# A hybrid attention and DeltaNet block on eight cores: x loaded ahead of w_ada, its norm applied by diagonal products, its low halves on VectorE, and a fifth load slot

### Which function is being tuned?

```python
cond = silu(c)
mod = cond @ w_ada + b_ada            # 2048 x 12288
sh_m, sc_m, ga_m, sh_f, sc_f, ga_f = split(mod, 6)
h = rms_norm(x, norm_mix_pre) * (1 + sc_m) + sh_m
y = hybrid_mixer(h, w_in, ...)        # 8 softmax heads with forget gates, 8 gated DeltaNet heads
x = x + ga_m * rms_norm(y, norm_mix_post)
h = rms_norm(x, norm_ffn_pre) * (1 + sc_f) + sh_f
y = conv_ffn(h, w_up, ..., w_down)
x = x + ga_f * rms_norm(y, norm_ffn_post)
```

### What does the change do?

- SP now loads the constants in two pieces: `ident`, `ones` and the small columns first, the masks (`cst_masks`) behind the seventh load. Then `b_ada`, `c`, the four loads of x, and only then `MIX_LOADS`.
- The norm's factor isn't applied to x. ScalarE takes the root per block (`x_root`), VectorE the reciprocal and ident times it (`x_diag`, 128x128), and `turn_x` becomes a product of x with that diagonal, which turns and scales at once. ScalarE copies the banks as before, now between the squares.
- `x_lo` moves from GpSimd to VectorE, into `A_ORDER`; within a quarter the order is shift, shift, x_lo, lo, shift, x_lo, shift, x_lo, ada, x_lo, lo, ada, lo.
- `vec`'s other columns are copied behind `ada` 0 instead of `ada` 4; five small GpSimd loads wait for `x_root`.
- Slot 9 stays in use for ten loads after the stage. `MIX_SLOT` follows from the new order: `ada` 8, 9, 10 and 11 are now the first loads of slots 7, 8, 9 and 10, and `ada` 12 follows `ada` 7 in slot 0. The list of loads is the same.

```diff
@@ -98,12 +96,12 @@
-A_ORDER = [("ada", n) for n in range(8)]
+A_ORDER = [("diag", 1), ("ada", 0), ("diag", 2), ("ada", 1), ("diag", 3)] + [("ada", n) for n in range(2, 8)]
 for _q in range(4):
-    A_ORDER += [("mods", _q), ("shift", 4 * _q), ("lo", 3 * _q), ("shift", 4 * _q + 1)]
     _next = [("ada", n) for n in range(8 * _q + 8, 8 * _q + 16)] if _q < 3 else []
-    A_ORDER += _next[:1] + [("shift", 4 * _q + 2), ("lo", 3 * _q + 1), ("shift", 4 * _q + 3)]
-    A_ORDER += _next[1:2] + [("lo", 3 * _q + 2)] + _next[2:]
+    A_ORDER += [("mods", _q), ("shift", 4 * _q), ("shift", 4 * _q + 1), ("x_lo", 4 * _q), ("lo", 3 * _q)]
+    A_ORDER += [("shift", 4 * _q + 2), ("x_lo", 4 * _q + 1), ("shift", 4 * _q + 3), ("x_lo", 4 * _q + 2)]
+    A_ORDER += _next[:1] + [("x_lo", 4 * _q + 3), ("lo", 3 * _q + 1)] + _next[1:2] + [("lo", 3 * _q + 2)] + _next[2:]
@@ -149,11 +147,11 @@
         continue
-    _free = (0, 1, 2, 7, 8, 9, 10) if _at < N_PHASE_A else (0, 1, 2, 10) if _at < N_KV_SLOT_END else (0, 1, 2)
+    _free = (0, 1, 2, 7, 8, 9, 10) if _at < N_PHASE_A else (0, 1, 2, 9, 10) if _at < N_PHASE_A + 10 else (0, 1, 2, 10) if _at < N_KV_SLOT_END else (0, 1, 2)
     _last = {s: max([a for a in range(_at) if MIX_SLOT[a] == s], default=-1) for s in _free}
...
         MIX_SLOT.append(min(_free, key=lambda s: freed(_last[s]) if _last[s] >= 0 else 7.5))
-    elif _at < N_PHASE_A + 4:
+    elif _at < N_PHASE_A + 5:
         MIX_SLOT.append(min((s for s in _free if _last[s] < N_PHASE_A), key=lambda s: freed(_last[s])))
@@ -329,15 +327,21 @@
+        x_diag = [fq[:, b * P:(b + 1) * P] for b in range(4)]
+
+        def xn_at(b, k4):
+
+            return xnT[:, :].rearrange("p (k t) -> p k t", k=KB)[:, 4 * k4:4 * k4 + 4, b * P:(b + 1) * P]
+
...
-            x_in0 x_in1 x_in2 x_in3 cleared vec_t vec_ready cond_ready x_scaled xt_done xn_ready
+            x_in0 x_in1 x_in2 x_in3 cleared vec_t vec_ready cond_ready x_root x_diag xt_done xn_ready
@@ -524,14 +528,18 @@
-            sp.dma_start(cst[:, :], consts).then_inc(S["cst_in"], 16)
+            sp.dma_start(cst[:, 0:C_INC], consts[:, 0:C_INC]).then_inc(S["cst_in"], 16)
             sp.wait_ge(S["cleared"], 1)
...
                 .then_inc(S["rows_in1"], 16)
+            for b in range(4):
+                sp.dma_start(x_tok[b], xw[b * P:(b + 1) * P, :]).then_inc(S[f"x_in{b}"], 16)
             for at in range(len(MIX_LOADS)):
                 mix_load(at)
+                if at == N_RAW + N_EARLY - 1:
+                    sp.dma_start(cst[:, C_INC:N_CONST], consts[:, C_INC:N_CONST]).then_inc(S["cst_masks"], 16)
@@ -655,12 +663,15 @@
             def turn_x(b):
-                pe.wait_ge(S["x_scaled"], b + 1)
+                pe.wait_ge(S["x_diag"], b + 1)
                 for k4 in range(4):
...
                         pe.wait_ge(S["xn_ready"], idx - 1)
-                    turn(G[2 + idx % 2], x_tok[b][:, k4 * 512:(k4 + 1) * 512]).then_inc(S["xt_done"], 1)
+                    for h in range(GRP):
+                        last = mm(G[2 + idx % 2][:, h * P:(h + 1) * P], x_tok[b][:, (4 * k4 + h) * P:(4 * k4 + h + 1) * P],
+                                  x_diag[b], start=True, stop=True)
+                    last.then_inc(S["xt_done"], 1)
@@ -1081,28 +1093,28 @@
-            for b in range(4):
-                act.dma_start(x_tok[b], xw[b * P:(b + 1) * P, :]).then_inc(S[f"x_in{b}"], 16)
             act.wait_ge(S["vec_ready"], 1)
...
             act.wait_ge(S["cleared"], 2)
+
+            def x_copies(b):
+
+                for k4 in range(4):
+                    act.wait_ge(S["xt_done"], 4 * b + k4 + 1)
+                    A(xn_at(b, k4), G[2 + k4 % 2][:, :].rearrange("p (k t) -> p k t", k=4), ACT.Copy)\
+                        .then_inc(S["xn_ready"], 1)
+
             for b in range(4):
...
                 ch(A(junk0, x_tok[b], ACT.Square, accum_out=st[:, b:b + 1]))
-            ch(rsqrt(st[:, 4:8], st[:, 0:4], 1.0 / D))
-            for b in range(4):
-                A(x_tok[b], x_tok[b], ACT.Copy, scale=st[:, 4 + b:5 + b]).then_inc(S["x_scaled"], 1)
-                for k4 in range(4):
-                    idx = 4 * b + k4
-                    act.wait_ge(S["xt_done"], idx + 1)
-                    A(xnT[:, :].rearrange("p (k t) -> p k t", k=KB)[:, 4 * k4:4 * k4 + 4, b * P:(b + 1) * P],
-                      G[2 + idx % 2][:, :].rearrange("p (k t) -> p k t", k=4), ACT.Copy).then_inc(S["xn_ready"], 1)
+                A(st[:, 4 + b:5 + b], st[:, b:b + 1], ACT.Sqrt, scale=1.0 / D, bias=eps).then_inc(S["x_root"], 1)
+                if b:
+                    x_copies(b - 1)
+            x_copies(3)
             act.wait_ge(S["fab_in"], 32)
...
             A(fab_hi[:, :], fab_raw[:, :], ACT.Copy).then_inc(S["fab_split_hi"], 1)
-            act.wait_ge(S["xn_ready"], 16)
-
             act.wait_ge(S["ada_step"], 2 * (N_RAW + N_EARLY))
@@ -1463,22 +1475,18 @@
             pool.dma_start(mask_b, tmask.to_broadcast([P, T])).then_inc(S["own_in"], 16)
-            for k, name in enumerate(("fox_forget_bias", "gdn_dt_bias", "gdn_A_log")):
-                pool.dma_start(hb[:, k * NH:(k + 1) * NH], I[name].to_broadcast([P, NH])).then_inc(S["small_in"], 16)
-            for k, name in enumerate(("fox_out_norm", "gdn_out_norm")):
-                pool.dma_start(gain_rows[:, k * HD:(k + 1) * HD], I[name].to_broadcast([P, HD])).then_inc(S["small_in"], 16)
-
-            pool.wait_ge(S["x_scaled"], 1)
+
+            pool.wait_ge(S["x_root"], 4)
+            for i, name in enumerate(("fox_forget_bias", "gdn_dt_bias", "gdn_A_log")):
+                pool.dma_start(hb[:, i * NH:(i + 1) * NH], I[name].to_broadcast([P, NH])).then_inc(S["small_in"], 16)
+            for i, name in enumerate(("fox_out_norm", "gdn_out_norm")):
+                pool.dma_start(gain_rows[:, i * HD:(i + 1) * HD], I[name].to_broadcast([P, HD])).then_inc(S["small_in"], 16)
             nc.gpsimd.memset(fab_raw[:, KB * NFAB:FAB_W], 0.0).then_inc(S["fab_padded"], 1)
...
                 .then_inc(S["fab_in"], 16)
-            for k in range(KB):
-                pool.wait_ge(S["h_hi_done"], k + 1)
-                TT(xs(x_lo, k), xs(xnT, k), xs(x_hi, k).bitcast(F32), ALU.subtract).then_inc(S["h_ready"], 1)
-
             def chunk_rows(n):
@@ -1569,6 +1578,15 @@
             copy(vec[:, 0:P], G[0][:, 0:P]).then_inc(S["vec_ready"], 1)
+            v.wait_ge(S["cst_in"], 16)
+
+            def diagonal(b):
+
+                v.wait_ge(S["x_root"], b + 1)
+                ch(nc.vector.reciprocal(st[:, 4 + b:5 + b], st[:, 4 + b:5 + b]))
+                TS(x_diag[b], ident, st[:, 4 + b:5 + b], None, ALU.mult).then_inc(S["x_diag"], 1)
+
+            diagonal(0)
             v.wait_ge(S["vec_ready"], 1)
@@ -1587,9 +1605,11 @@
             for kind, n in A_ORDER:
-                if kind == "ada":
+                if kind == "diag":
+                    diagonal(n)
+                elif kind == "ada":
                     run(ada(n, n + 1), 2)
-                    if n == 4:
+                    if n == 0:
                         v.wait_ge(S["vec_t"], 2)
@@ -1604,6 +1624,9 @@
                     shift(n)
+                elif kind == "x_lo":
+                    v.wait_ge(S["h_hi_done"], n + 1)
+                    TT(xs(x_lo, n), xs(xnT, n), xs(x_hi, n).bitcast(F32), ALU.subtract).then_inc(S["h_ready"], 1)
                 else:
```

More of the change, by code:

```diff
@@ L49 @@
 NL = len(LEVELS)
-C_ID, C_ONE, C_INC, C_STR, C_ML1, C_MU = 0, 128, 256, 384, 512, 640
+C_ID, C_ONE, C_PAD, C_EPS, C_VALID = 0, 128, 256, 256 + NCK, 258 + NCK
+C_INC, C_STR, C_ML1, C_MU = 264, 392, 520, 648
 C_NEG = C_MU + P * (NL + 1)
 C_FOLD = C_NEG + P
[L55 to L58, removed]
+N_CONST = C_FOLD + OWN
 V_BADA, V_C = 0, 96
@@ L335, in build @@
         ident, ones, eps, one = cs(C_ID), cs(C_ONE), cs(C_EPS, 1), cs(C_EPS + 1, 1)
-        names = """cst_in rows_in1 rows_in2 small_in own_in fab_in fab_stored
+        names = """cst_in cst_masks rows_in1 rows_in2 small_in own_in fab_in fab_stored
             raw0 raw1 raw2 raw3 raw4 raw5 raw6 raw7 raw8 raw9 raw10 more0 more1 more2
             hi_ready lo_ready w_used ada_step ada_sum_done ada_taken
-            x_in0 x_in1 x_in2 x_in3 cleared vec_t vec_ready cond_ready x_scaled xt_done xn_ready
+            x_in0 x_in1 x_in2 x_in3 cleared vec_t vec_ready cond_ready x_root x_diag xt_done xn_ready
             mod_ready h_scaled h_shifted h_hi_done h_ready
@@ L738, in _ @@
             pe.wait_ge(S["fab_lg"], 1)
+            pe.wait_ge(S["cst_masks"], 16)
             mm(G[0][:, 0:64], cs(C_INC), R_t[:, 0:64], start=True, stop=True)
@@ L1489, in _ @@
             pool.wait_ge(S["small_in"], 5 * 16)
+            pool.wait_ge(S["cst_masks"], 16)
             chunk_rows(0)
@@ L1743, in _ @@
             nc.vector.memset(S_t, 0.0).then_inc(S["state_ready"], 1)
+            v.wait_ge(S["cst_masks"], 16)
             def step(n, rest):
```

### What does the profiler show before the change?

One profiled execution on the slowest core, in us unless ns is written; L12 is line 12 of the kernel. 1 busy time (PEld: TensorE's weight loads), 2 busy tenths in 40 slices (PEclk: granted clock), 3 DMA queues, 4 the chain that ended last, 5 costly groups with the idle time before them and its releaser, 6 DMA issues.

```text
span 1338.4 us, 14416 instructions; the slowest of 8 cores (1326.5 to 1338.4 us)
## 1 busy us (share of the span) xinstructions
PE 1125.3 (84%) x5438; PEld 822.2 (61%) x5438; DVE 1030.7 (77%) x1233; ACT 668.6 (50%) x855; POOL 45.5 (3%) x56
## 2 busy tenths in 40 slices
PE   0476669799989997899999886998999998898987
PEld 0355557687767776788877675756555654544443
DVE  0678869867886876678777677588899998889797
ACT  3622236646445363422323123376777866667666
POOL 2011110000000000000001000000000000000000
PEclk9687779999999998899999788998999999999999
DMA  9798952747666554456748997699999999999995
GB/s 269 223 283 267 290 166 86 192 121 215 166 161 192 190 170 129 155 178 206 233 136 243 281 284 250 213 313 319 327 331 328 335 328 337 329 327 335 326 340 193
DMA packets 149254, 326.82 MB, mean 244 GB/s; under 512 B 6098, under 2 KB 61570, under 8 KB 142974
## 3 DMA queue, kind: packets, MB, share of 16 engines
q1 hardware_dynamic: 146560, 316.06, 74.2%
q0 software_dynamic: 2016, 5.60, 2.6%
q10 hardware_dynamic: 608, 4.23, 1.0%
HBM read 325.31 MB, written 0.56 MB: 243 GB/s over the span
## 4 chain that ended last, share of the span: by engine, by line
PE 34%; DMA 30%; DVE 24%; ACT 5%; issue 4%; SPq 3%; POOL 0%; DVEq 0%; ACTq 0%
DVE w_lo L1520 9%; DMA raw<-w_ada 7%; DMA raw<-w_up 6%; DVE ada_one L1560 4%; DMA raw_ffn<-w_up 4%; PE acc L588 4%; PE acc L590 4%; PE acc L592 4%; DMA raw<-w_in 4%; SPq L517 3%; PE G L618 3%; DMA raw_ffn<-w_down 2%; DVE gate L1560 2%; PE nbG L826 2%; ACT w_hi L1073 2%
## 5 line engine op out<-in xcount | busy, mean ns | idle before, releaser
L1073 ACT ACTIVATE w_hi<-raw 128x1024 fp32r<-128x1024 f32 x164 | 167.9, 1052 | 165.0 <-DMA raw<-w_in 136.5
L1520 DVE TENSOR_TENSOR w_lo<-raw,w_hi 128x1024 fp32r<-128x1024 f32 x164 | 197.9, 1222 | 42.9 <-ACT w_hi L1073 42.3
L1520 DVE TENSOR_TENSOR w_lo<-raw_ffn,w_hi 128x1024 fp32r<-128x1024 f32 x176 | 209.7, 1219 | 26.6 <-ACT w_hi L1073 26.1
L1073 ACT ACTIVATE w_hi<-raw_ffn 128x1024 fp32r<-128x1024 f32 x176 | 180.2, 1054 | 70.6 <-DMA raw_ffn<-w_up 27.6
L588 PE MATMUL acc<-x_hi,w_hi 128*128 128x512 f32 x416 | 174.8, 420 | 9.3 <-DVE w_lo L1520 8.9
L590 PE MATMUL acc<-x_lo,w_hi 128*128 128x512 f32 x416 | 173.9, 418 | 0.0
L592 PE MATMUL acc<-x_hi,w_lo 128*128 128x512 f32 x416 | 172.1, 414 | 0.0
L1560 DVE SCALAR_TENSOR_TENSOR ada_one<-raw,cond,ada_one 128x1024 f32<-128x1024 f32 x97 | 124.4, 1282 | 22.8 <-DMA raw<-w_ada 20.1
L588 PEld LDWEIGHTS acc<-x_hi,w_hi 128*128 128x128 f32 x416 | 82.6, 199 | 27.7 <-issue 12.0
L1047 PE MATMUL G<-w_hi,hid 128*128 128x512 f32 x176 | 79.0, 449 | 18.7 <-DVE w_lo L1520 18.4
L592 PEld LDWEIGHTS acc<-x_hi,w_lo 128*128 128x128 f32 x416 | 82.5, 198 | 15.4
(11 more groups left out here) (384 smaller groups left out, 2062.4 us busy)
## 6 DMA issues: line engine op xcount, KB each, us to landing
raw<-w_ada SPq DMA_DIRECT2D x62, 1024.0 KB, 6.9
raw_ffn<-w_up SPq DMA_DIRECT2D x52, 1024.0 KB, 23.3
raw<-w_in SPq DMA_DIRECT2D x49, 1024.0 KB, 7.7
raw_ffn<-w_down SPq DMA_DIRECT2D x26, 1024.0 KB, 28.6
raw<-w_up SPq DMA_DIRECT2D x20, 1024.0 KB, 23.1
kv<-w_ada SPq DMA_DIRECT2D x32, 512.0 KB, 10.9
raw<-w_ada SPq DMA_DIRECT2D x24, 512.0 KB, 11.3
raw_ffn<-w_out SPq DMA_DIRECT2D x10, 1024.0 KB, 16.9
```

The source lines that it names most:

```text
L1073: A(part_at(w_hi, part), src_of(part), ACT.Copy).then_inc(S["hi_ready"], 1)
L1520: TT(part_at(w_lo, part), src_of(part), part_at(w_hi, part).bitcast(F32), ALU.subtract)\
```

### How long did it take before?

| | |
|---|---|
| median of 3 runs | 1333.31 us |
| the profiled execution's own time | 1340.17 us |
| its span on core 7 | 1338.4 us (all cores: 1326.5 to 1338.4) |
| PE busy | 1125.3 us, 84% |
| DVE busy | 1030.7 us, 77% |
| ACT busy | 668.6 us, 50% |
| POOL busy | 45.5 us, 3% |
| DMA | 326.82 MB, mean 244 GB/s |
| mean granted clock of the cores | 0.934 to 0.948 |

### Did it help?

The edit saved 0.64% of the run time.

The changed kernel takes 1324.0 us, the median of 6 runs (1321.32 to 1326.65), beside 1333.06 for the kernel before (1329.35 to 1337.39). The ratio is 0.9936, 95% interval [0.9919, 0.9952]: 0.64% or 8.5 us faster by the ratio, 9.1 by the medians. The forecast was 1322. A second comparison gave 0.9918 [0.9880, 0.9957].

A forecast was written before the change was run, and what follows sets the result against it. The first stage was taken as bound by transfers, VectorE and TensorE in turn. On core 7, -7.7 - 2.2 + 0.4 - 1.7 = -11.2 us, from the median 1333.3 to 1322; range 1312 to 1330.

The forecast's parts named there:

- mods(3): Start of the fourth mods step in the first stage; forecast for core 7 at 172.6 us instead of 182.54.
- x_lo: First stage: 0.61 us each on VectorE, 4.1 us of stretching per quarter goes; interval 34.8, two intervals -2.2 us.
- mods(0): Start of the first mods step, core 7: constants -2.8, x later +1.5, so -1.3, to 68.2 us.
- The slots: First stage: w_ada blocks 8 to 11 in unused slots end SP's wait at 65.75 us; 6.5 us of transfers regained.
- mods(1): Start of the second mods step, core 7: 103.0 us instead of 110.7, -7.7; after 106 would point to Rival C.
- The norm: Early first stage: roots and diagonals replace ScalarE's scalings, covered by waits of ScalarE and VectorE; worth 0.
- The tail: From the fourth mods step to TensorE's start: 5.0 us instead of 4.55, +0.4 us.
- The fifth slot's -1.7: Behind the stage: w_in load 15 waits for an earlier load's slot, VectorE's idle 1.7 us goes; bounds 0 and -4.
- Rival C: First stage: late DMA engines set the pace, new loads land only some 3 us earlier; -5 us, 1328; chance 0.22.
- B: First stage: transfers come well ahead, mods(0) at 60 us, loads pace the stage; -20 us, 1313; chance 0.20.
- D: First stage: stretching isn't GpSimd's, VectorE takes four x_lo on top, +2.8 us per interval; slower, 1339; chance 0.08.

The follow-up runs named there:

- e3: Changed kernel with the four loads of x issued from ScalarE's queue again; mods(0) at 68.2 us, ratio to the kernel before 0.9979 [0.9940, 1.0018].
- e4: Changed kernel with all constants in one load at the start; mods(0) at 67.4 us, first w_ada block at 26.9 us.
- e8: Changed kernel with the norm as before (four scalings on ScalarE, ident in the products); mods(0) at 67.7 us, second interval 36.2 against 34.9 and 35.7.
- e5: Changed kernel without slot 9 for the ten loads behind the first stage; ratio to the kernel before 0.9954 [0.9898, 1.0010].
- e1: Changed kernel with x_lo back on GpSimd and the old order within a quarter; last two intervals 35.9 us, ratio to the kernel before 1.0019 [0.9967, 1.0070].

### Why was the prediction right, and which steps were not?

**The total.** -11.2 us forecast, -9.1 by the medians. Direction and size held, but the size in part by luck: of the forecast's terms, the runs support some 5.5 us, half of what they were priced at, and the rest of the 9.1 lies in the later part, where the forecast had nothing. On core 7 alone, for which the sum was made, mods(3) came at 172.70 as forecast (172.6), but S0 only 8.2 us earlier than before (267.8 to 259.6).

**x_lo, right.** The price 0.61 was 0.68 to 0.69, with the next instruction starting 0.60 to 0.61 behind, the wait 0.3 was 0.33, the stretching went with GpSimd's instructions, the interval 34.8 is 34.6. Two such intervals: forecast -2.2, measured 2 x 1.3 less 0.3 of waits for w_ada.

**mods(0), missed in its parts.** Forecast -1.3 from -2.8 (constants) and +1.5 (x later). The first pair of profiles shows 69.8 to 68.2, which looks like a hit; over all profiles it is 68.9 and 68.9, and e3 and e4 show neither part beyond the scatter. The step took a queue for a line in which fewer bytes ahead means earlier. Here that didn't come out: the first block came 7 us earlier and the eighth at the same time.

**The slots, right mechanism, mis-sized.** I reckoned 6.5 us of lost transfers and let VectorE's list cap it, on core 7, whose second interval of 41.2 is 2 us above the mean of 39.2. On the mean of the cores that interval shrank by 4.3 in the first pair of profiles (39.2 to 34.9) and by 3.1 in the second (38.8 to 35.7), of which 2 to 3 are the slots and up to 1.3 x_lo, once transfers no longer hide it. The term of -7.7 for mods(1) on core 7 measured -6.5 there, and -5.9 on the mean of the first pair, -2.1 on that of the second. The working on one core of one execution made the term too large for the kernel as a whole: the core whose second interval is the longest is another one in each execution.

**The norm, zero for too few reasons.** Its place on the path could have been the wait for `xt_done`, not the idle time of ScalarE and VectorE. I had seen that wait and only asked whether the new kernel meets it, not what the old norm would have cost in its place. e8 shows that wait, 6.5 to 10.9 us of SP's time, but no cost beyond the scatter.

**The tail.** +0.4: TensorE starts 4.98 us behind mods(3) instead of 4.55. The fifth slot's -1.7: 0. From mods(3) to S0 it took 0.9 us more than before on the mean of both pairs (85.3 to 86.2), where the forecast had 1.3 less. The wait that I wanted gone is 0.61 in e5 without the fifth slot too.

**Rival C** is in part true: the hole in the transfers was worth less than its bytes. Its sum for the stage, -5, is nearer to the 5.5 us at S0 than the forecast's -11.2; its mark, mods(1) after 106, wasn't reached (103.1 and 105.5). B would have needed mods(0) by 62, and no kernel had that. D fell in e1: no stretched instruction without GpSimd.

### What carries over to other kernels?

Put the milestones of a stage (here the four mods steps) in a table over all cores and two or more executions before working out a sum on one core: here an interval that was the same everywhere to 0.1 us was an engine's list, and one that scattered by 2 us was a wait for transfers. A gain in an engine's list shows only where no transfer hides it, so take the two together. And ask of each part what it would cost to put it back, next to what it costs to add it.

### What did the runs show of the hardware?

- A GpSimd tensor_tensor of 128x512 in float32 added 0.9 to 1.1 us to the VectorE shift or sum beside it, and took 1.26 us itself at best (1.54 in the median, 2.38 at most); on VectorE the same work cost 0.60 to 0.69. Moving it to VectorE made that busier engine's list 1.3 us shorter per four.
- The first of eight 1 MB blocks landed 7 us earlier in all kernels with the new first part (33 to 26 us), and the first mods step, which waits for the eighth, stood where it was (68.9 us on the mean in both groups): how early the first of this row of transfers landed said nothing on the last.
- Taking 0.75 MB from the front of the queue, or x from one queue to another, moved the time at which the 8 MB behind them had been used by no more than the 1 to 2 us that it scatters (mods(0) at 67.4 and 68.2, beside 68.2 and 69.8).
